# Local attention woven into the heads of latent attention, with reciprocals and scaling as steps of their own

### What is the reference?

```python
def hybrid_layer(x, ...):
    h = rms_norm_2(x, norm_g)
    proj = h @ w_in
    (q_lat, kv_lat, k_rope, g_mla, c_h, c_b, c_c, g_conv,
     s_q, s_k, s_v, g_swa) = jnp.split(proj, offsets, axis=-1)
    y_mla = mla_mixer(...) * jax.nn.silu(g_mla)
    ...

def mla_mixer(...):   # per head, per block of 128 queries
    ...
    sc = jnp.where(causal[None, None], sc, NEG_INF)
    p = jax.nn.softmax(sc, axis=-1).astype(v.dtype)
    return jnp.einsum('bhqk,bkhd->bqhd', p, v)

def swa_mixer(q, k, v, q_norm, k_norm, sinks):
    ...
    qb = q.reshape(b, nb, BLOCK, SWA_KV_HEADS, SWA_GROUP, SWA_HEAD_DIM)   # nb = 4 blocks
    kb, vb = _band(k), _band(v)            # keys of the block before and of this one
    sc = jnp.einsum('bnqkgd,bnskd->bnkgqs', qb, kb) * (SWA_HEAD_DIM ** -0.5)
    sc = sc - slopes[...] * dist[...]
    sc = jnp.where(valid[None, :, None, None], sc, NEG_INF)
    p = jax.nn.softmax(jnp.concatenate([sc, sink], axis=-1), axis=-1)[..., :-1]
    o = jnp.einsum('bnkgqs,bnskd->bnqkgd', p, vb)
```

### What was edited?

The local attention is cut into 20 steps (scores of half the heads, scores of the other half with maximum and exponentials, sum with reciprocal and scaling, transposes, product with the values), and they are woven into the heads from the tenth step of the heads on, by the string LAYER. One dense step stands after each step of the heads; five steps of local attention, and seven dense steps, stand behind the last step of the heads. The reciprocal of a head's sums on VectorE and the scaling on GpSimd, which stood in step A, now stand in step B of the head before. The same is done for the blocks (step "r" of WINDOW). Blocks 0, 1 and 3 share one buffer and block 2 has the other; the buffers lie where keys and queries of early heads were. The splits of the latent attention's gated outputs become a step named y.

```diff
+LAYER = ("qqqd" * 4 + "q" + "hd" * 9 + "hdx" * 3 + "hd" + "hdx" * 5 + "hd" + "hdxx" * 2 + "hdx" + "hdxx" + "hdxy" + "dx"
+         + "xdxdx" + "ddd")
+WINDOW = "a0 b0 r0 t0 s0 a1 b1 r1 t1 s1 a2 b2 r2 a3 b3 t2 r3 s2 t3 s3".split()
+HOME, BEFORE = [0, 0, 1, 0], [None, 0, None, 1]
...
-        self.Y = [self.pair(*a) for a in ((83, 85), (87, 89), (91, 93), (95, 97), (99, 101), (109.5, 111.5), (113.5, 115.5),
-                                          (117.5, 103), (43, 45), (47, 49), (51, 53), (55, 57))]
+        self.Y = [self.pair(*a) for a in ((83, 85), (87, 89), (91, 93), (75, 77), (79, 81), (109.5, 111.5), (113.5, 115.5),
+                                          (117.5, 103.5), (43, 45), (47, 49), (51, 53), (55, 57))]
...
-        self.ZZ, self.WP, self.SO = [R(43, 8, 256), R(51, 8, 256)], [R(75, 2, 2, 512), R(59, 2, 2, 512)], R(67, 4, 512)
+        self.ZZ, self.WP, self.SO = [R(43, 8, 256), R(51, 8, 256)], [R(95.5, 2, 2, 512), R(67, 2, 2, 512)], R(59, 4, 512)
...
         k = self.k
         self.name = f"l{l}"
         self.latents(l)
-        rest = self.dense_rest(l)
-        self.weave((self.qk(l), 3), (self.some(rest, 4), 1))
-        self.weave((self.heads(l), 1), (self.some(rest, 19), 1))
-        self.weave((self.windows(l), 2), (rest, 1))
+        self.play(LAYER, q=self.qk(l), h=self.heads(l), x=self.windows(l), d=self.dense_rest(l))
...
-        def A(n):
+        def A(n, g):
             lo = 128 if n == 0 else 0
             w = 256 - lo
             k0 = (n - 1) * 128 + lo
-            for g in range(2):
-                for jj in range(2):
-                    ps = self.take((l, "z", n, g, jj))
-                    self.wait_ge(act, (l, "wt", 4))
-                    for x in range(2):
-                        j = 2 * jj + x
-                        ins = self.mm(ps[:, x * 256 + lo:x * 256 + 256],
-                                      k.SQT[j][64 * g:64 * g + 64, n * 128:n * 128 + 128],
-                                      k.SQT[4][64 * g:64 * g + 64, k0:k0 + w], True, True)
-                    ins.then_inc(*pe.inc((l, "z", n, g, jj)))
-                    self.give((l, "z", n, g, jj), (dve, (l, "z", n, g, jj)))
-            yield
-            yield
+            for jj in range(2):
+                ps = self.take((l, "z", n, g, jj))
+                self.wait_ge(act, (l, "wt", 4))
+                for x in range(2):
+                    j = 2 * jj + x
+                    ins = self.mm(ps[:, x * 256 + lo:x * 256 + 256],
+                                  k.SQT[j][64 * g:64 * g + 64, n * 128:n * 128 + 128],
+                                  k.SQT[4][64 * g:64 * g + 64, k0:k0 + w], True, True)
+                ins.then_inc(*pe.inc((l, "z", n, g, jj)))
+                self.give((l, "z", n, g, jj), (dve, (l, "z", n, g, jj)))
...
-        for s in range(6):
-            if s < 4:
-                yield from A(s)
-            if 1 <= s < 5:
-                B(s - 1)
-                yield
-            if s >= 2:
-                C(s - 2)
-                yield
+        for step, n in WINDOW:
+            n = int(n)
+            if step == "a":
+                A(n, 0)
+            elif step == "b":
+                A(n, 1)
+            elif step == "t":
+                B(n)
+            elif step == "s":
+                C(n)
+            yield
...
     def layer(self, l):
         k = self.k
         self.latents(l)
-        rest = self.dense_rest(l)
-        self.weave((self.qk(l), 3), (self.some(rest, 4), 1))
-        self.weave((self.heads(l), 1), (self.some(rest, 19), 1))
+        self.play(LAYER, q=self.qk(l), h=self.heads(l), x=self.windows(l), d=self.dense_rest(l), y=self.head_splits(l))
+        self.gated(l, range(8, 12))
+
+    def head_splits(self, l):
         for m in range(4):
             self.out_split(l, m)
-        self.weave((self.windows(l), 2), (rest, 1))
-        self.gated(l, range(8, 12))
+        yield
 
     def out_split(self, l, m):
         k = self.k
...
                     *dve.inc((l, "max", h, q)))
             self.wait_ge(dve, (l, "max", h, 1))
             self.ts(nm, mx, -sc, ALU.mult).then_inc(*dve.inc((l, "nm", h)))
+
+        def R(h):
             self.wait_ge(act, (l, "exp", h, 1))
-            self.e.reciprocal(rc, rs).then_inc(*dve.inc((l, "rc", h)))
+            self.e.reciprocal(S2[:, h % 2, 3, :], S2[:, h % 2, 2, :]).then_inc(*dve.inc((l, "rc", h)))
 
         def B(h):
             for i, (at, n) in ((1, (512, 512)), (2, (1024, 256))):
         for s in range(10):
             if s < 8:
                 A(s)
+                if s == 0:
+                    R(s)
                 yield
             if 1 <= s < 9:
+                if s < 8:
+                    R(s)
                 B(s - 1)
                 yield
             if s >= 2:
...
         sink = k.pc(f"sink{l}", 0, 8)
         S = k.LST[:, 272:352].rearrange("p (b k h) -> p b k h", b=2, k=5)
 
-        def A(n):
-            Z, lo = k.ZZ[n % 2], 128 if n == 0 else 0
-            mx, nm, rs, es, rc = (S[:, n % 2, i, :] for i in range(5))
+        def A(n, g):
+            Z, lo = k.ZZ[HOME[n]], 128 if n == 0 else 0
             self.wait_ge(k.s("c2", 16), 0)
-            if n >= 2:
-                self.wait_ge(pe, (l, "zt", n - 2, 1, 1))
-            for g in range(2):
-                for jj in range(2):
-                    h0 = 4 * jj + g
-                    self.wait_ge(pe, (l, "z", n, g, jj))
-                    self.stt(Z[:, h0:h0 + 3:2, lo:256],
-                             k.bank[l, "z", n, g, jj][:, :].rearrange("p (x k) -> p x k", x=2)[:, :, lo:256], 0.125,
-                             al[:, h0:h0 + 3:2, lo:256], ALU.mult, ALU.add).then_inc(*dve.inc((l, "z", n, g, jj)))
-            yield
+            if BEFORE[n] is not None:
+                self.wait_ge(pe, (l, "zt", BEFORE[n], 1, 1))
+            for jj in range(2):
+                h0 = 4 * jj + g
+                self.wait_ge(pe, (l, "z", n, g, jj))
+                self.stt(Z[:, h0:h0 + 3:2, lo:256],
+                         k.bank[l, "z", n, g, jj][:, :].rearrange("p (x k) -> p x k", x=2)[:, :, lo:256], 0.125,
+                         al[:, h0:h0 + 3:2, lo:256], ALU.mult, ALU.add).then_inc(*dve.inc((l, "z", n, g, jj)))
+
+        def M(n):
+            Z, lo = k.ZZ[HOME[n]], 128 if n == 0 else 0
+            mx, nm, rs, es, rc = (S[:, HOME[n], i, :] for i in range(5))
             self.wait_ge(dve, (l, "z", n, 1, 1))
+            if BEFORE[n] is not None:
+                self.wait_ge(k.s("win_pool"), (l, "p", BEFORE[n]))
             self.e.tensor_reduce(out=mx, in_=Z[:, :, lo:256], op=ALU.max, axis=AX.X).then_inc(*dve.inc((l, "wmax", n)))
             self.wait_ge(dve, (l, "wmax", n))
             self.tt(mx, mx, sink, ALU.max).then_inc(*dve.inc((l, "max", n)))
             self.wait_ge(dve, (l, "max", n))
             self.ts(nm, mx, -1.0, ALU.mult).then_inc(*dve.inc((l, "nm", n)))
             self.tt(es, sink, mx, ALU.subtract).then_inc(*dve.inc((l, "es", n)))
+
+        def R(n):
+            mx, nm, rs, es, rc = (S[:, HOME[n], i, :] for i in range(5))
             self.wait_ge(act, (l, "es", n))
             self.tt(rc, rs, es, ALU.add).then_inc(*dve.inc((l, "sum", n)))
             self.wait_ge(dve, (l, "sum", n))
             self.e.reciprocal(rc, rc).then_inc(*dve.inc((l, "rc", n)))
-            yield
 
         def B(n):
             if n == 0:
                 return
             for g in range(2):
                 self.wait_ge(pe, (l, "zt", n, g, 0))
-                if n >= 2:
-                    self.wait_ge(pe, (l, "so", n - 2))
-                self.cp(k.WP[n % 2][:, g, 0, :], k.bank[l, "zt", n, g, 0][:, :]).then_inc(*dve.inc((l, "zt", n, g, 0)))
-        for s in range(6):
-            if s < 4:
-                yield from A(s)
-            if 1 <= s < 5:
-                B(s - 1)
-                yield
-            if s >= 2:
-                yield
+                if BEFORE[n] is not None:
+                    self.wait_ge(pe, (l, "so", BEFORE[n]))
+                self.cp(k.WP[HOME[n]][:, g, 0, :], k.bank[l, "zt", n, g, 0][:, :]).then_inc(*dve.inc((l, "zt", n, g, 0)))
+        for step, n in WINDOW:
+            n = int(n)
+            if step == "a":
+                A(n, 0)
+            elif step == "b":
+                A(n, 1)
+                M(n)
+            elif step == "r":
+                R(n)
+            elif step == "t":
+                B(n)
+            yield
 
 
 class Scalar(Engine):
...
     def heads(self, l):
         k = self.k
         S2 = k.LST[:, 208:272].rearrange("p (b k q) -> p b k q", b=2, k=8)
+
+        def P(h):
+            rc, P = S2[:, h % 2, 3, :], k.PB[h % 2]
+            self.wait_ge(k.s("head_dve"), (l, "rc", h))
+            for q in range(4):
+                w = slice(P_AT[q], P_AT[q] + 128 * (q + 1))
+                self.ts(P[:, w], P[:, w], rc[:, q:q + 1], ALU.mult).then_inc(*k.s("head_pool").inc((l, "p", h)))
         for s in range(10):
```

(85 more changed lines are left out.)

### Where does the old version spend its time?

One profiled execution on the slowest core, in us unless ns is written; L12 is line 12 of the kernel. 1 busy time (PEld: TensorE's weight loads), 2 busy tenths in 40 slices (PEclk: granted clock), 3 DMA queues, 4 the chain that ended last, 5 costly groups with the idle time before them and its releaser, 6 DMA issues.

```text
span 1643.6 us, 23774 instructions
## 1 busy us (share of the span) xinstructions
PE 1492.7 (91%) x10032; PEld 1155.1 (70%) x10032; DVE 805.6 (49%) x1255; ACT 584.4 (36%) x1012; POOL 269.5 (16%) x225
## 2 busy tenths in 40 slices
PE   6998897987899999999988999988898899998899
PEld 3676675875688888888766777666676677766667
DVE  7766855245543323223445554356534655435652
ACT  4265231245333222322333434134523343323441
POOL 0000232001001101100012332222101233222210
PEclk9999999998899999999989999999998999999999
DMA  9258242521222232332311121201222112120121
GB/s 376 71 116 109 70 171 106 165 83 44 72 90 90 90 103 90 104 121 92 119 47 39 52 77 53 76 26 52 72 95 84 39 52 78 51 77 26 52 90 64
DMA packets 51369, 143.12 MB, mean 87 GB/s; under 512 B 13248, under 2 KB 17984, under 8 KB 50496
## 3 DMA queue, kind: packets, MB, share of 16 engines
q1 hardware_dynamic: 51264, 141.60, 27.2%
HBM read 136.90 MB, written 4.69 MB: 86 GB/s over the span
## 4 chain that ended last, share of the span: by engine, by line
PE 72%; DVE 12%; ACT 8%; issue 3%; POOL 1%; DMA 1%; SPq 1%; DVEq 0%; ACTq 0%
PE b L394 71%; ACT arena L2148 5%; DVE arena L1260 2%; DVE ring L1260 2%; DVE arena L1268 2%; PE b L397 1%; ACT ring L2151 1%; POOL arena L2793 1%; DVE arena L1978 1%; ACT L2148 1%; ACT arena L2151 1%; DVE X L1260 1%; DVE arena L2111 1%; ACT tile L2151 1%; DVE arena L1936 1%
## 5 line engine op out<-in xcount | busy, mean ns | idle before, releaser
L394 PE MATMUL b<-tile,ring 128*128 128x512 f32 x2288 | 702.4, 401 | 14.8 <-ACT tile L2151 7.7
L394 PE MATMUL b<-HR,ring 128*128 128x512 f32 (+1 forms) x1888 | 625.1, 407 | 62.9 <-DVE ring L1260 34.9
L394 PEld LDWEIGHTS b<-tile,ring 128*128 128x128 f32 x2288 | 435.1, 191 | 122.4 <-issue 14.3
L394 PEld LDWEIGHTS b<-HR,ring 128*128 128x128 f32 (+1 forms) x1888 | 363.1, 192 | 163.9 <-issue 61.6
L1260 DVE TENSOR_TENSOR ring<-ring,ring 128x1024 fp32r<-128x1024 f32 x186 | 254.8, 1372 | 298.6 <-ACT ring L2151 294.8
L2151 ACT ACTIVATE ring<-ring 128x1024 fp32r<-128x1024 f32 x186 | 195.6, 1054 | 210.2 <-PE b L394 210.2
L394 PE MATMUL b<-arena 64*64 64x64 f32 (+10 forms) x3104 | 232.2, 286 | 26.4 <-issue 9.7
L394 PEld LDWEIGHTS b<-arena 64*64 64x64 f32 (+5 forms) x3104 | 149.3, 149 | 98.1 <-issue 70.6
L1260 DVE TENSOR_TENSOR arena<-arena 128x512 f32<-128x512 f32 (+7 forms) x206 | 110.7, 569 | 74.8 <-ACT arena L2148 53.7
L2151 ACT ACTIVATE arena<-b 128x512 f32<-128x512 f32 (+2 forms) x146 | 78.2, 559 | 193.2 <-PE b L394 153.2
L2793 POOL TENSOR_SCALAR arena<-arena 128x128 f32<-128x128 f32 (+1 forms) x64 | 87.1, 1377 | 209.0 <-DVE arena L1983 209.0
(11 more groups left out here) (117 smaller groups left out, 985.7 us busy)
## 6 DMA issues: line engine op xcount, KB each, us to landing
ring<-in_ws SPq DMA_DIRECT2D x218, 512.0 KB, 3.5
arena<-in_ws SPq DMA_DIRECT2D x15, 512.0 KB, 15.3
arena<-in_lw SPq DMA_DIRECT2D x2, 1280.0 KB, 5.5
X<-in_xT SPq DMA_DIRECT2D x2, 1024.0 KB, 6.3
arena<-scr_kpad SPq DMA_DIRECT2D x8, 256.0 KB, 11.5
X<-in_xT SPq DMA_DIRECT2D x1, 2048.0 KB, 8.0
outT<-X SPq DMA_DIRECT2D x8, 256.0 KB, 2.0
arena<-in_cst SPq DMA_DIRECT2D x1, 1088.0 KB, 5.0
```

The costliest lines, as they stand in the source:

```text
L394: return self.e.matmul(out, lhsT, rhs, start=start, stop=stop, skip_group_check=True)
```

### What were the times without the change?

| | before |
|---|---|
| median of three runs | 1652.15 us |
| profiled execution, its own time | 1645.37 us |
| its span in the profile | 1643.6 us |
| mean granted TensorE clock | 0.959 |
| TensorE busy | 1492.7 us (91%) |
| VectorE busy | 805.6 us (49%) |
| ScalarE busy | 584.4 us (36%) |
| GpSimd busy | 269.5 us (16%) |

### What happened to the run time?

New time over old: 0.9973, so close to no change.

With the change the kernel takes 1645.30 us (median of 20 runs) against 1649.89 us for the kernel before in the same session. The ratio is 0.9973, with a 95% interval of 0.9964 to 0.9982. So it is faster by 0.27%, and by 4.6 us from median to median, where 23 us were forecast. 1645.30 us lies just inside the stated range of 1612 to 1646 us, but only a fifth of the forecast gain came, and less than the 0.5% that was given a chance of 0.84.

What follows compares the result with a forecast made beforehand. TensorE was taken to bound the kernel, its matrix work unchanged. From 1652 us, 21 us of waits and 7 us of clock gained, less 5 us of new cost, gave 1652 - 23 = 1629 us, range 1612 to 1646 us.

Steps and rivals of the forecast that it cites:

- three terms: Over the two local attention stages: 21 us of waits gone, 7 us of clock regained, 5 us of new cost.
- The waits removed: Local attention, both layers: TensorE's waits for VectorE's low parts and GpSimd's scaling, together 26 us, four fifths gone, 21 us.
- The new cost: VectorE's queue in the heads gets longer and the last block stands close to the end, put at 5 us.
- the last block stands close to the end: End of the woven order: one of two reasons given for the 5 us of new cost.
- The clock: Local attention stretch at granted clock 0.77: lowered clock regained, estimated at 3.5 us per layer, 7 us.
- its matrix work does not change: Whole kernel: TensorE bounds it and has the same matrix work, so only idle time and lowered clock can be gained.
- Why the split is late: Local attention blocks: VectorE waits for ScalarE's eight exponentials before the split, as sum and reciprocal share a step.
- The rival to a slower kernel: Second half of heads: VectorE's queue costs 2 us at some 15 block steps per layer, about 1684 us; slower: 0.06.

### Why was the prediction wrong?

The prediction gave 1629 us (1612 to 1646), from 26 us of waits of which four fifths would go (21 us), 7 us of clock regained, and 5 us of new cost. The measured time is 1645.30 us, 4.6 us better than the 1649.89 us of the kernel before. That it still falls inside the range, by 0.7 us, is the width of the range and not the reasoning: two of the three terms missed.

**The main cause.** The change takes out some 21 us of TensorE's waits and puts 17.7 us of new ones in their place, most of them at the end of each layer. At a layer's first output block the kernel after is about 7.4 us ahead in the first layer and 7.3 us in the second (9.3 and 9.2 us, less the 1.9 us of the last block's product, which it has still to do). 96 matmuls later it is 1.2 us ahead in each. What stands there is a lump of 9.2 us on ScalarE and VectorE (a table load, four gates of the convolution, four gated products and their splits), and then the same work for the local attention. The change puts the lump ahead of the copies of the last block's transposes, and TensorE waits 5.9 us for them in each layer. With only these transposes moved ahead of the lump the kernel took 1640.72 us, and with the lump spread over four dense steps 1640.11 us. By their ratios to the kernel before (0.9943 and 0.9949, against 0.9973 for the change as it was made) that is 5 and 4 us better. The first interval (0.9927 to 0.9959) lies wholly below that of the change (0.9964 to 0.9982), the second (0.9930 to 0.9969) overlaps it a little. So the lump is shown as a cause, and it is worth 4 to 5 us of the 18 us that are missing. The rest of the new waits is the last block's own chain: with the lump spread, the first layer was 11.1 us ahead of the kernel before when TensorE came to the local attention's outputs, and over the next 48 matmuls it lost 6.8 us, 4.3 us of them in four waits. That this chain bounds the end is read from the trace; no kernel was run in which it comes earlier.

**The waits removed: the size came out, not the make-up.** 21 us were to go out of 26 us of waits for splits and scaling, read where the local attention stood. In those two stretches they fell to 9.5 us, but the blocks now stand in the heads as well. Over both whole layers the waits for splits and scaling fell from 38.9 to 24.2 us, by 14.7 us. The other 6.8 us were waits for VectorE's copies of transposes, which the prediction did not count. That the total of 21.5 us meets 21 us is luck.

**The new cost, put at 5 us: the step that failed.** The prediction named "the last block stands close to the end" but gave it a guess for a price. The new waits are 17.7 us, 11.8 of them the two of 5.9 us. The place could be seen in the two kernels: the dense step without matmuls that holds the gates stands between the product of block 2 and the transposes of block 3.

**The clock, put at 7 us: regained in part, and nothing came of it.** The estimate took the stretch 1110 to 1125 us of the kernel before, at a granted clock of 0.77, as 15 us x 0.23 = 3.5 us for each layer. It so counted the lowered clock also where TensorE stood idle; over its 9.46 busy us it comes to about 2.2 us, an estimate. Over the same matmuls of both layers (617.5 us before, 615.1 us after), TensorE was busy at the lower of its two levels (a granted clock of 0.5, 1.2 instead of 2.4 GHz) for 36.5 us before and 26.3 us after. At twice the speed that would be some 5 us, an estimate. But its busy time there went from 564.6 to 565.8 us. So the matmuls took about 6 us more at a given clock, and the prediction's "its matrix work does not change" holds for their number only. About half of this can be named: the score matmuls of a block, with 64 rows, were busy 21.2 us before and 24.4 us after, since for two of the four blocks sixteen in a row became two groups of eight:

```profile
1108.18 2.96 PE L394 MATMUL b<-arena 64*128 64x256 f32 x16
...
1060.69 1.99 PE L398 MATMUL b<-arena 64*128 64x256 f32 x8
```

The first line is of the kernel before, the second of the kernel after. What the other half is stays open. At the end of a layer the new wait also lowered the clock again: from 1155 to 1170 us the granted clock was 0.77 on average, after TensorE had stood still for 5.9 us, and the eight matmuls of the last product took 3.69 us where they take 1.94 us at full clock.

**Why the split is late: only half right.** The prediction said that VectorE waits in its own program for ScalarE's exponentials, and that a reciprocal of its own cures this. But ScalarE makes the high part of the same weight unit behind the same exponentials, and VectorE's low part has to wait for it: in the kernel after, the split of the last block still comes 2.93 us too late, and VectorE itself had stood idle for 4.37 us until ScalarE's part was there:

```profile
1141.58 1.23 DVE L1260 TENSOR_TENSOR ring<-ring,ring 128x1024 fp32r<-128x1024 f32 x1 [4.37 <-ACT ring L2166]
...
1142.95 0.47 PE L398 MATMUL b<-HR,ring 128*128 128x512 f32 x1 [2.93 <-DVE ring L1260]
```

The cost of the joined step is another one. Its reciprocal starts GpSimd's scaling just when VectorE comes to the split, and both read the on-chip memory. In the kernel before (VectorE waits 0.55 us more for ScalarE's part after its reciprocal, so the wait for the exponentials did not delay this split):

```profile
1112.32 4.22 DVE L1260 TENSOR_TENSOR ring<-ring,ring 128x1024 fp32r<-128x1024 f32 x1 [0.55 <-ACT ring L2151]
...
1111.86 3.60 POOL L2790 TENSOR_TENSOR arena<-arena 128x2048 f32<-128x2048 f32 x1 [11.49 <-DVE arena L2120]
```

The split takes 4.22 us instead of 1.2 us and ends 1.1 us after the scaling (1116.54 and 1115.46). The Trainium skill, in "SBUF — State Buffer", section "Who interferes with whom", says that a VectorE instruction with two inputs in that memory contends with a GpSimd instruction that reads it, and that the port pair they share is an exclusive lock. The trace agrees, since the split ends 1.08 us after the scaling, about its usual time. Three other splits of the layer took 2.5, 3.3 and 3.3 us beside a scaling.

**The two halves of the change only work together.** With the steps of their own alone the kernel took 1654.80 us (3.5 us slower than before), and with the weave alone 1666.89 us (15.6 us slower). Together they are 4.6 us faster. Without the weave the scaling still meets the splits (2.5, 2.5, 3.3 and 3.3 us in the first layer), and TensorE waits 5.8 us in each layer for the scaling of a late head; with the weave but joined steps, four splits in each layer took 2.5 to 4.2 us. With the reciprocals joined again in the heads only, the time was that of the change (1645.67 us), so it is the blocks' steps that matter.

**The rival to a slower kernel.** It had VectorE's longer queue hold up splits and banks throughout the second half of the heads. In the woven part of the first layer (1020 to 1140 us) this came to five waits of 0.7 to 1.6 us, 6 us in all, not to 2 us at each of 15 steps. With the joined steps, though, the weave did become slower.

### What carries over to other kernels?

When work is moved forward to fill gaps, price what stands at the end of the stage once it has gone, from its rows and step by step: the last item's chain, and any lump of work of other engines that shares their queues. Follow the same instruction through both traces, since a gain that is there in the middle and gone at the end points at the place. And place a step that starts a second engine's work so that this work does not run beside the one instruction that the bottleneck waits for.

### What did the runs show of the hardware?

GpSimd's scaling of 128x2048 elements took 3.60 us in most places and 5.08 us at one block in each layer of the kernel after. There, in the first layer, VectorE's split was issued 0.40 us into it and kept its 1.21 us, while in the kernel before a split issued 0.46 us into a scaling took 4.22 us and the scaling kept its 3.60 us. Which of the two loses can so go either way at nearly the same distance, and no run here says what decides it.

Sixteen score matmuls of 64 rows, eight on each half of the 128 partitions, took 2.96 us in a row. Their starts lie 0.22 us apart, but 0.11 us behind the change from one half to the other, so there two of them run side by side. Cut into two groups of eight, each group of one half alone, they take 1.99 us for a group, and this overlap is gone.

The table load ahead of the gates took 1.28 us, and the next function started 0.01 us behind it.
